# Four value units side by side over parts of the width, with the first weight parts issued from ScalarE's queue

## The diff under test

The first parts of the four first value-weight blocks are issued from ScalarE's queue, ahead of its table load; all other loads stay on SyncE's. The list of the early splits is in a new order: the first part of all eight blocks (x 15 to 12, value weights 0 to 3), then the second part of all, then the third. TensorE works on the four value units side by side: all four over chunks 0-1, then all four over 2-3, then over 4-7; inside a unit both token blocks are taken for one part before the next. Units 2 and 3 get banks of the score tile arg 0. The x blocks 13 and 12, which came whole, come in three parts. GpSimd no longer splits weight block 1; ScalarE does all high splits, and one semaphore counts them.

```diff
-FIRST_BLOCKS = (NTB - 1, NTB - 2)
+TOP = NKT - 1
+SIDE_BY_SIDE = 4
+FIRST_BLOCKS = range(NTB - SUB, NTB)
 PARTS = [slice(0, 2), slice(2, 4), slice(4, DCH)]
...
     if kind == "v":
         _, g, t, half = unit
         top = t * SUB + SUB - 1 - 2 * half
+        if t == TOP:
+            return [(part.start * PIECES // DCH, [x_loads(top)[i], x_loads(top - 1)[i]] +
+                     [w_loads(G_V, HP * g + j)[i] for j in range(HP)]) for i, part in enumerate(PARTS)]
...
 SPLITS = {
-    -55: [('x', 15, 0), ('w', 6, 1, 0), ('w', 6, 0, 0), ('x', 15, 1), ('w', 6, 0, 1), ('w', 6, 1, 1), ('x', 15, 2), ('w', 6, 0, 2), ('w', 6, 1, 2), ('x', 14, 0), ('x', 14, 1), ('w', 6, 2, 0), ('x', 14, 2), ('w', 6, 3, 0), ('w', 6, 2, 1), ('w', 6, 3, 1), ('w', 6, 2, 2), ('w', 6, 3, 2)],
-    -50: [('x', 12, None), ('x', 13, None)],
+    -55: [('x', 15, 0), ('w', 6, 0, 0), ('w', 6, 1, 0), ('x', 14, 0), ('w', 6, 2, 0), ('w', 6, 3, 0), ('x', 13, 0), ('x', 12, 0), ('x', 15, 1), ('w', 6, 0, 1), ('w', 6, 1, 1), ('x', 14, 1), ('w', 6, 2, 1), ('w', 6, 3, 1), ('x', 13, 1), ('x', 12, 1), ('x', 15, 2), ('w', 6, 0, 2), ('w', 6, 1, 2), ('x', 14, 2), ('w', 6, 2, 2), ('w', 6, 3, 2), ('x', 13, 2), ('x', 12, 2)],
...
+        def bank_of(u):
+
+            if 2 <= u < SIDE_BY_SIDE:
+                return arg[0][:, (u - 2) * BANK:(u - 1) * BANK]
+            return proj[u % 2]
...
+        ACT_LOADS = [LOAD["w", G_V, chunk, 0] for chunk in range(2 * HP)]
+
         @block.sync
         def _(sync):
...
             for i in range(N_FIRST):
-                load(i)
+                if i not in ACT_LOADS:
+                    load(sync, i)
...
-                for s in (1, 0):
+                in_parts = [range(part.start, part.stop) for part in PARTS] if t == TOP else [range(DCH)]
+                for s, chunks in [(s, chunks) for chunks in in_parts for s in (1, 0)]:
                     first = (SUB - 2 - 2 * half + s) * PART
                     tok = slice(first, first + PART)
-                    for d in range(DCH):
+                    for d in chunks:
                         for m, (a, b) in enumerate(((xt_hi, w_hi), (xt_hi, w_lo), (xt_lo, w_hi))):
                             prods.append((slice(s * HW, (s + 1) * HW), a[:, t % X_TILES, d, tok], b[:, slot:slot + HP, d, :],
-                                          d == 0 and m == 0, d == DCH - 1 and m == 2))
+                                          d == 0 and m == 0 and (s == 1 or t != TOP), d == DCH - 1 and m == 2))
...
-                if piece == 0:
-                    if u >= 2:
-
-                        pe.wait_ge(proj_free[bank(u)], taken(u - 2))
+                if piece == 0 and u >= SIDE_BY_SIDE:
+
+                    former = u - SIDE_BY_SIDE if u < SIDE_BY_SIDE + 2 else u - 2
+                    pe.wait_ge(proj_free[bank(u)], taken(former))
...
-            for u in range(NPRE):
+            for part in PARTS:
+
+                for u in range(SIDE_BY_SIDE):
+                    for piece in range(part.start * PIECES // DCH, part.stop * PIECES // DCH):
+                        unit_piece(u, piece)
+            for u in range(SIDE_BY_SIDE, NPRE):
...
             def split_high(i):
-                if on_pool(i):
-                    return
-
                 act.wait_ge(*landed(i))
...
+            for i in ACT_LOADS:
+                load(act, i)
             nc.scalar.preload_act_table_set(TABLES)
...
             def split_low(i):
 
-                dve.wait_ge(*high_ready(i))
+                dve.wait_ge(high_done, i + 1)
```

More of the change, by code:

```diff
@@ L494, in layer_program @@
         part_loaded = {i: sem(f"part_loaded{i}") for i in range(NL) if RAW_PLACE[i][1] is None}
-        high_done, pool_high_done, split_done = sem("high_done"), sem("pool_high_done"), sem("split_done")
+        high_done, split_done = sem("high_done"), sem("split_done")
         unit_done = sem("unit_done")
@@ L586, in seen_by @@
                                                               STEPS[n][2]:width(n)]
[L588 to L595, removed]
         def split_scale(i):
@@ L616, in high_low_place, with load @@
             return tuple(v[:, t, first:first + 2, g * HW:(g + 1) * HW] for v in (v_hi, v_lo))
+        def load(queue, i):
+            what = LOADS[i]
+            slot, _, former = RAW_PLACE[i]
+            if former is not None:
+                queue.wait_ge(split_done, former + 1)
+            place = raw_slots[slot]
+            if what[0] == "own":
+                src, place = x_own[what[1]], place[:, 0:X_PIECE * OWN_H]
+            elif what[0] == "wo":
+                src = w_out[what[1]]
+            else:
+                src = x_blocks[what[1]] if what[0] == "x" else w_blocks[what[1], what[2]]
+                cols = chunks_of(what)
+                cols = slice(cols.start * PART, cols.stop * PART)
+                src, place = src[:, cols], place[:, cols]
+            queue.dma_start(place, src).then_inc(landed(i)[0], 16)
+        ACT_LOADS = [LOAD["w", G_V, chunk, 0] for chunk in range(2 * HP)]
         @block.sync
         def _(sync):
[L621 to L637, removed]
             for i in range(N_FIRST):
-                load(i)
+                if i not in ACT_LOADS:
+                    load(sync, i)
             sync.dma_start(taps[:, :, :], conv_taps_in).then_inc(small_loaded, 16)
@@ L738, in unit_piece @@
                         pe.wait_ge(mixl_done, PART_OF_CHUNK[EARLY_CHUNKS[i // 3]] + 1)
-                    last = mm(proj[bank(u)][:, cols], lhs, rhs, start=start, stop=stop, skip_group_check=True)
+                    last = mm(bank_of(u)[:, cols], lhs, rhs, start=start, stop=stop, skip_group_check=True)
                 if piece == PIECES - 1:
@@ L886, in take_unit @@
                 kind = unit[0]
-                src = proj[bank(u)]
+                src = bank_of(u)
                 if kind in "ho":
@@ L1301, in weights_low @@
                                         ALU.subtract).then_inc(wtl_done, 1)
[L1303 to L1311, removed]
             def gate_conv(p):
@@ L1326, in mix @@
                 nc.gpsimd.tensor_tensor(bz[:, p, 0, :], bz[:, p, 0, :], bz[:, p, 1, :], ALU.mult).then_inc(mixed, 1)
[L1328 to L1331, removed]
             for n in range(NS):
                 weights_low(n)
[L1334 to L1337, removed]
                 for p in range(CHUNKS):
```

## What the kernel has to compute

```python
def reference(x, w_in, conv_w, w_out, ln_gain, ln_bias):
    h_res = x
    for layer in range(DEPTH):          # DEPTH = 1
        proj = jnp.einsum('bsd,de->bse', h_res, w_in[layer])
        b_c, c_c, h_c, z_c, q, k, v, z_a = jnp.split(proj, 8, axis=-1)
        conv_out = jax.nn.silu(z_c) * _short_conv(b_c, c_c, h_c, conv_w[layer])
        attn_out = jax.nn.silu(z_a) * _stick_breaking_attention(q, k, v)
        mix = jnp.concatenate([conv_out, attn_out], axis=-1)
        sub = jnp.einsum('bse,ed->bsd', mix, w_out[layer])
        h_res = _layer_norm(DEEPNORM_ALPHA * h_res + sub, ln_gain[layer], ln_bias[layer])
    return h_res
```

## Baseline

| | |
|---|---|
| time, median of 3 runs | 332.35 us |
| profiled execution, its own time | 332.81 us |
| span of its slowest core | 331.0 us (cores: 328.1 to 331.0) |
| TensorE busy | 316.3 us, 96% |
| VectorE busy | 217.1 us, 66% |
| ScalarE busy | 184.8 us, 56% |
| GpSimd busy | 55.2 us, 17% |
| read from and written to HBM | 32.68 MB, 1.05 MB |

### One profiled run, no edit

How to read it: one execution, slowest core, us unless ns; L and a number is a source line. 1 busy time by engine, 2 the same in 40 slices (tenths; PEclk the granted TensorE clock), 3 DMA queues, 4 the chain that set the end, 5 groups by cost and what they waited for, 6 DMA issues and landing times.

```text
span 331.0 us, 6739 instructions; the slowest of 8 cores (328.1 to 331.0 us)
## 1 busy us (share of the span) xinstructions
PE 316.3 (96%) x2878; PEld 212.5 (64%) x2878; DVE 217.1 (66%) x337; ACT 184.8 (56%) x252; POOL 55.2 (17%) x50
## 2 busy tenths in 40 slices
PE   6499999999999999999999999999999999999991
PEld 2288644854488857588886578547876467775440
DVE  2654555749843764752767876476989987686276
ACT  3544363537635555543575776947689576557221
POOL 2200000002110010120221012122422312231403
PEclk9589999999999999999999999999999999999997
DMA  5999920077730211212322543120344322000003
GB/s 117 298 324 319 320 103 0 2 181 219 192 113 0 72 59 65 63 45 86 99 93 66 132 133 122 62 65 12 110 129 134 129 64 66 2 1 2 0 2 127
DMA packets 11839, 34.17 MB, mean 103 GB/s; under 512 B 1568, under 2 KB 3104, under 8 KB 11808
## 3 DMA queue, kind: packets, MB, share of 16 engines
q1 hardware_dynamic: 11808, 33.73, 34.1%
HBM read 32.68 MB, written 1.05 MB: 102 GB/s over the span
## 4 chain that ended last, share of the span: by engine, by line
PE 92%; DVE 3%; DMA 2%; SPq 1%; POOL 0%; issue 0%; DVEq 0%
PE proj L739 74%; PE arg L787 5%; PE o_acc L816 4%; PE arg L765 4%; DMA raw<-in_w_blocks_dram 2%; PE sums L781 2%; PE arg L852 2%; SPq L637 1%; DVE stats L1240 1%; DVE raw L1236 1%; DVE raw L1250 1%; POOL w_hi L1310 0%; PE proj L852 0%; DVE raw L1278 0%; DVE w_lo L1048 0%
## 5 line engine op out<-in xcount | busy, mean ns | idle before, releaser
L1300 POOL TENSOR_TENSOR wt_lo<-wt,wt_hi 128x640 f16<-128x640 f32 (+11 forms) x24 | 42.4, 1765 | 229.1 <-ACT wt_hi L957 229.1
L739 PE MATMUL proj<-w_hi,xt_hi 128*128 128x256 f16 x256 | 71.6, 280 | 6.2 <-DVE w_lo L1048 6.2
L739 PE MATMUL proj<-w_lo,xt_hi 128*128 128x256 f16 x256 | 71.4, 279 | 0.0
L739 PE MATMUL proj<-w_hi,xt_lo 128*128 128x256 f16 x256 | 71.3, 278 | 0.0
L739 PE MATMUL proj<-xo_hi,w_hi 128*128 128x256 f16 (+1 forms) x192 | 53.3, 277 | 0.0
L739 PE MATMUL proj<-xo_hi,w_lo 128*128 128x256 f16 (+1 forms) x192 | 53.2, 277 | 0.0
L739 PE MATMUL proj<-xo_lo,w_hi 128*128 128x256 f16 (+1 forms) x192 | 53.2, 277 | 0.0
L739 PE MATMUL proj<-xt_hi,w_hi 128*128 128x512 f16 x128 | 48.6, 380 | 0.0
L739 PE MATMUL proj<-xt_lo,w_hi 128*128 128x512 f16 x128 | 48.5, 379 | 0.0
L739 PE MATMUL proj<-xt_hi,w_lo 128*128 128x512 f16 x128 | 48.5, 379 | 0.0
L1048 DVE SCALAR_TENSOR_TENSOR w_lo<-raw,w_hi 128x1024 f16<-128x1024 f32 (+2 forms) x31 | 34.8, 1131 | 6.8 <-POOL w_hi L1310 3.6
(11 more groups left out here) (118 smaller groups left out, 492.5 us busy)
## 6 DMA issues: line engine op xcount, KB each, us to landing
raw<-in_w_blocks_dram SPq DMA_DIRECT2D x20, 512.0 KB, 4.3
raw<-in_x_blocks_dram SPq DMA_DIRECT2D x8, 512.0 KB, 4.7
raw<-in_w_out_dram SPq DMA_DIRECT2D x8, 512.0 KB, 4.1
v_all<-in_x_blocks_dram SPq DMA_DIRECT2D x5, 512.0 KB, 9.0
k_all<-in_w_blocks_dram SPq DMA_DIRECT2D x5, 512.0 KB, 11.2
v_all<-in_w_blocks_dram SPq DMA_DIRECT2D x3, 512.0 KB, 12.8
raw<-in_x_own_dram SPq DMA_DIRECT2D x4, 288.0 KB, 13.5
raw<-in_x_own_rows_dram SPq DMA_DIRECT2D x2, 512.0 KB, 4.7
```

The lines of the kernel that those rows point to most:

```text
L739: last = mm(proj[bank(u)][:, cols], lhs, rhs, start=start, stop=stop, skip_group_check=True)
L1300: nc.gpsimd.tensor_tensor(seen(wt_lo[:, n % 2, :], n), seen(wt[:, :], n), seen(wt_hi[:, n % 2, :], n), ALU.subtract).then_inc(wtl_done, 1)
```

## Forecast, written ahead of the run

The start of TensorE's work was taken as the bound, with 10.2 us lost to idling and low clock. Key units near 29 us instead of 36.4 gave 332.35 - 7.3 = 325.0 us, 8 times in 10 between 322.8 and 329.0.

## Timing with the edit

The edit saved 1.2% of the run time.

The changed kernel takes 328.05 us (median of 4 runs, 327.25 to 328.21) against 332.18 us for the kernel before, run on the same chip: a ratio of 0.9875, 95% interval 0.9851 to 0.9899, 4.1 us faster. The time lies inside the forecast range (322.8 to 329.0), in its upper part; the forecast gain was 7.3 us.

The account below looks back on a forecast made before the run.

Parts of the forecast that it names:

- the forecast gain: At the kernel's end: key units beginning near 29 us instead of 36.4 make the whole kernel 7.3 us faster.
- the move of GpSimd's splits: Early splits: all 24 high splits on ScalarE at 0.42 to 0.63 us, 12 us in all, less than PE's 20.6.
- That the gain reaches the end: Behind the value units: everything depends on PE's progress, DMA engines are quiet from 40 us, so the 7.3 us should arrive.
- The low clock as a part of the loss: Value units before the change: of 10.2 us lost, 6.2 were idle and about 4 due to the low clock.
- 1 to 2 us of gaps left, half a microsecond of later start and about 1 us of low clock: Losses left in the value units after the change, so that the key units begin near 29 us instead of 36.4.
- The forecast start: First key product: the key units begin near 29 us instead of 36.4.
- the first eight parts: Loads at the start: two queues issue the first part of the width by about 2.6 us instead of one by 4.5.
- The second queue: Loads at the start: two queues issue the first 1 MB by about 2.6 us instead of one by 4.5.
- the forecast's way to a slower kernel: First eight parts land together at 8 to 9 us, PE starts 3 us later and cold; about 333.5 us; slower 0.03.

Follow-up runs that it names:

- run 20: Not a run label: the words are from "had run 20 products at half clock", said of core 4 of the unfilled changed kernel, 332.26 us.

## Looking back

### Why the prediction was right, and its gain too large

**The cause.** The kernel is faster because TensorE waits less for its first operands. One part of the width now carries the products of four value units, and ScalarE has taken over the splits of one weight block that GpSimd made slowly. These two together, with all loads on one queue, took 332.01 us where the kernel before took 336.30 (ratio 0.9863, 0.9833 to 0.9894); with the second queue added, on the same chip, it was 332.26. On the slowest core of the first chip the waits after the first product fell from 6.18 to 2.50 us and the products at half clock from 30 to 15, while the first product came 1.13 us later. Counted from the start of one product to the start of the next, with 0.109 us as the full pace, the waits cost 6.66 us before and 2.67 after, and the low clock 3.33 and 1.71: 3.99 + 1.62 - 1.13 = 4.48 us, by which the key units begin sooner.

**What of it is the new order.** The order and GpSimd's split were always changed together, and the new list of loads was not tried without the new order. The forecast saw the move of GpSimd's splits only as work added to ScalarE and gave the slow split in the kernel before no price. But in the kernel before, on seven of eight cores, both waits behind the first product ended with the low part of the second value weight block, which VectorE writes once GpSimd has written the high part; the eighth core shows it for the first wait only. On the slowest core GpSimd took 0.61 and 1.53 us for splits of 256 and 512 columns, which ScalarE made in 0.42 and 0.63 us, and ScalarE had nothing to do when those two parts landed. The second wait would have ended 1.53 - 0.63 = 0.9 us sooner with that split on ScalarE. So an estimate is that 0.9 us of the 4.48 is owed to the place of the split, and some 3.6 us to the order. No run shows this division.

**That the gain reaches the end.** The forecast was that everything behind the value units depends on TensorE's progress. It held to 0.1 us: from the first key product to the end the slowest core took 294.5 us before and 294.4 us after.

**The low clock as a part of the loss.** The forecast put 4 us of the old start down to the low clock; on the slowest core it was 3.3 us, and the rest is the pace, which was taken too fast, and the way the ends of the waits are counted. That the clock costs time of its own was shown by adding work: the kernel before with 44 matmuls on constants, four as warm-up and 40 in its waits, had no product at half clock on any core (the kernel before, on the first chip, had 16 to 30) and took 335.94 us against 337.27 (0.9958, 0.9935 to 0.998). So about 1.4 us of the old start can be had through the clock alone, after what the added products cost where a wait was shorter than they. On the slowest core of the kernel before, the granted clock was 0.50 after TensorE had idled 4.42 us up to 11.04 us. On the two slowest cores after the change it fell to half about 1 us behind the ends of waits of 2.50 and 2.95 us, and stayed full behind waits of 1.5 to 1.7 us on three others. The length of a wait does not settle it alone: after idling 1.26 us one core began its products at half clock, after 1.24 us another at full. The Trainium skill, "TensorE: Matmul & The Clock Gate" (Part 1), says that the throttled state is the default and that activity releases it; the trace agrees: the warm-up matmuls of 512 columns step by 0.43 us, those of the key units, after long busy stretches, by 0.215.

**The step that failed: "1 to 2 us of gaps left, half a microsecond of later start and about 1 us of low clock".** All three were too small for the slowest core. The forecast had the first product at 6.0 to 6.3 us, 20.6 us of products, 1 to 2 us of gaps and 1 us of low clock, and so the key units near 29 us. From start to start of the products it was 6.75 + 20.93 + 2.67 + 1.71 = 32.06 us. The last term of these is 15 products at twice their length and the steps beside them; the second is the pace, 0.109 us in place of 0.107 (144 products from 16.34 to 32.06 us). The forecast start was met by three cores (29.27, 28.74, 29.02), which waited 1.5 to 1.7 us and kept the full clock; the two slowest waited 2.50 and 2.95 us, ran 15 products each at half clock and began at 32.06 and 31.67. The metric takes the slowest core, and the sum was made for a typical one.

**How much of it was luck.** The range of 322.8 to 329.0 us held the time because it was wide: a gain of 4.1 us instead of 7.3 lies near its upper end. Faster, which had a chance of 0.92, came true in that the whole interval of the ratio lies below 1. If only 2% or more counts as faster, which the forecast 325.0 would have been, the measured 1.25% is "same", which had a chance of 0.05.

**What made the wait.** The forecast took the first eight parts to be there in time since they were issued by 2.6 us. The first part of the fourth weight block, issued at 2.20 us on ScalarE's queue, took 7.58 us, while that core's DMA engines moved 129 GB/s from 6 to 8 us. The other parts due next had landed: ScalarE split without a wait for data from 9.80 to past 14 us. Splits are made and counted in one order, so one late part holds them all.

**The second queue.** The forecast let two queues start the loads sooner and gave that no price of its own. The runs give it none that can be seen: 332.26 us with it, 332.01 without, where the intervals would hide about 1 us, and two parts issued from it in the kernel before gave 0.998 (0.9952 to 1.0008). On one core the fourth weight block's part was split at 8.16 us with it and at 6.15 without, but then another part was late, and the waits summed to 1.68 and 1.80 us. The Trainium skill, "DMA: Bandwidth & Descriptors" (Issuing engines are not separate DMA queues), says that issuing from several engines only saves the sequencer's time; the runs agree. That all parts would land together and TensorE start 3 us later, the forecast's way to a slower kernel, was not seen: the first products came at 5.9 to 7.5 us, before at 5.6 to 7.0.

**What stays open.** How the gain divides between the order of the units, the order of the loads and the place of the split. Whether the slowest core's half-clock products cost the metric 1.6 us on the first chip. On another chip, filling the changed kernel's waits with 24 matmuls left the time where it was (332.36 against 332.26 us): it brought 1.7 us on the one core that had run 20 products at half clock, and cost 1.9 us on the core that had no wait to fill. Why a transfer of 128 KB took 7.58 us early on was not tried either.

### What to carry to other kernels

Where the first products starve for data, let each megabyte that lands feed as many products as it can (all pairs of the parts present, in as many accumulators as there is room) before more depth is asked for: it shortens the waits, and also keeps TensorE's clock up. Sum such a start for the slowest core, not for a typical one, since arrival times differ by microseconds between cores and one late part in a strict order of consumption holds up the rest. Before a wait is put down to the arrival of data, look at which split ended it: a slow engine in the chain between the landing and the product can be part of the wait. A second issuing queue brought nothing here.

### What the runs showed of the hardware

The same kernel before took 332.2, 337.3 and 336.3 us on three chips. On the first, TensorE's granted clock was 1.00 from 22 to 200 us on all eight cores, before and after the change. On the other two it was 0.81 in stretches between 17 and 40 us, in every kernel traced and on all cores but two, a level that is neither full nor half; core 0 of the kernel after on the third chip:

```profile
17.00:20.00 3.00, 3.00 (x26) 2.49 (x24) 1.37 (x3) 1.74 (x3) 0.00 (x0) 0.81 0.98 358
20.00:24.00 4.00, 4.00 (x33) 3.32 (x31) 2.78 (x5) 1.99 (x4) 0.00 (x0) 0.81 0.97 325
24.00:28.00 4.00, 4.00 (x32) 3.31 (x31) 1.29 (x3) 2.02 (x3) 0.00 (x0) 0.81 0.92 288
28.00:33.00 5.00, 5.00 (x38) 3.83 (x36) 4.81 (x6) 3.68 (x6) 0.00 (x0) 0.85 1.03 334
33.00:40.00 7.00, 7.00 (x34) 3.17 (x33) 3.92 (x7) 3.56 (x6) 0.00 (x0) 1.00 1.00 334
```

The products are slower there, 33 in 4 us, where the first chip had 39 (22 to 26 us) and 40 (26 to 30 us). The ratio of the change did not move with it: 0.9875 on the first chip, 0.9881 on the third. The Trainium skill, "TensorE: Matmul & The Clock Gate" (Part 1), tells of such a state of 13/16 under dense work on several cores, held while the load lasts; here the clock was back at 1.00 at 33 us on this core although TensorE stayed busy (its mean from 40 to 100 us was 0.95), and one chip of three showed none from 22 to 200 us.
